# A hybrid decoder step on eight cores: first unit in eight slices of one k, sums of squares taken from x_T on chip

## The chip, the cores and the metric

The kernel runs on the 8 cores of one Trainium2 chip. Its time is the device time of the slowest core, in microseconds (us). The cores exchange nothing: each computes the output of one chunk of 128 tokens of the prompt, and of one of the eight sample sequences.

## What is computed

One layer. `x` is RMS-normalised per token, multiplied by `W_in` (1024 x 4608), and split into the inputs of three branches; their gated outputs are multiplied by `W_out` and added to `x`:

```python
h = x * rsqrt(mean(x*x) + eps) * norm_g
qa, ka, va, ga, xb, gb, qc, kc, vc, gc = split(h @ w_in)
oa = rmsnorm(retention(qa, ka, va))            # 4 heads, linear recurrence over chunks of 128 tokens
ob = rglru(causal_conv4(xb))                   # linear recurrence over all tokens
oc = sliding_window_attention(rmsnorm(qc), rmsnorm(kc), vc)   # window 128, a sink logit
y  = x + concat(oa*silu(ga), ob*silu(gb), oc*silu(gc)) @ w_out
```

There are 1024 prompt tokens of width 1024, and 8 sequences of 4 sample tokens. The root of the norm is one number r per token. It multiplies every product row of that token, so the kernel multiplies the raw `x` and applies r later; `norm_g` is put into `W_in`.

## The kernel before

**Tiling.** A core holds 8 chunks of the prompt (those before the start are zeros): OWN (7) is its own, PREV (6) the one before. Columns of `W_in` come in 9 units of 512 (`UNITS`: kvC, xb, qC, gC, q, gB, gA, k, v), numbered 0 to 8. A unit is 8 slices of k (128 of the 1024 inputs) and arrives as 4 pieces ("w", unit, p) of two slices, 512 KB each. All products are in fp32r in three passes: hi·hi, hi·lo, lo·hi. ScalarE writes the hi part of each piece (`activation` Copy, L950 for x, L962 for w), VectorE then the lo part (L1239, L1245). TensorE multiplies (L527 to L529, `three_pass`). The four sample tokens are multiplied in plain fp32 from the raw piece (`sample_rows`, L578).

**Order of the work.** TensorE runs through steps `hs` = 0 to 61: `main(hs)`, then `sample_rows`, then `side(hs)`. Steps 0 to 3 are unit kvC for OWN (bank `ob`) and PREV (bank `st`), steps 4 to 7 unit xb for chunks 6 and 7, steps 8 and 9 qC, 10 to 13 xb for chunks 0 and 1, 14 and 15 gC, 16 to 19 xb again, 20 and 21 q, 22 and 23 xb, and so on; the output product comes after step 61. `FEED` (L99 to L110) is the order of all pieces as (kind, which, part, due step). SyncE issues their DMAs in this order: 7 ring buffers `raw`, and buffers of their own for the first pieces. ScalarE and VectorE each loop over the steps in the same fixed order: first `side(hs)`, then every piece of FEED due by hs, then (VectorE) `after_pieces(hs)`. An engine that waits in `side` holds all pieces behind it.

**The sums of squares.** For each chunk a piece "t" brings x again in rows (tokens on partitions, `x_rows`, 512 KB), and ScalarE squares it with `accum_out` (L945), which leaves the sum of a token on its partition. The sample tokens' rows come by four small DMAs into a zeroed tile. GpSimd (`token_scale`, L1577 to L1588) makes r = (sum/1024 + eps)^-0.5 of it and the products `sck` with decay tables; `r_set` counts the chunks. For unit xb, whose products have tokens along the free axis, TensorE turns columns of r into rows (`turn_scales`, L647, into PSUM bank `tr`, at steps 7, 9, 15, 21: r67, r01, r23, r45), ScalarE copies them to `tok` (L1072, L1076), VectorE multiplies (`xb_rows`, L1378).

**The attention keys.** ScalarE's `attention_keys` (L986, in `side(4)`) squares the kvC products, scaled by r; GpSimd makes roots (L1606 to L1608, `k_pow`); VectorE's `prompt_keys` (L1505, in `side(6)`, L1509 and L1514) writes v_c and kn out of `st` and `ob`. TensorE's step 8 writes into `st` and so waits for `kn_set` and `vc_set` (L624, L625).

**The start.** x of OWN and PREV arrives whole (`first_x`), with w pieces (0,0) and (0,1) between them; TensorE runs 8 warm-up products (`WARM`, L886) until data is there. `cst` (L504) holds the sample's x, tables and the identity; `ng` is `norm_g`. Once, VectorE cuts the sample's x (L1549 to L1554).

**The steps around 14.** At step 14 VectorE cuts x of the ring for two chunks (L1239), then runs `softplus` (L1263, in `after_pieces(14)`, 28 small linked instructions); at step 16 `softmax_rows` (L1283). TensorE does `att_scores` in `side(15)` after r23.

Of the kernel before, what the change touches and what calls it, by code (L numbers as in the profile page):

```python
# [23 lines left out]
P = 128  # L24
D = 1024
# [65 lines left out]
def ring_block(n):  # L91
# [23 lines left out]
FIRST_W = FEED_AT["w", 0, 0]  # L115
FIRST_ROWS = (OWN, PREV, NCH, 0)
DIRECT = [i for i, (kind, a, b, _) in enumerate(FEED) if (kind == "x" and b is not None) or (kind == "t" and a in FIRST_ROWS)]
RINGED = [i for i in range(len(FEED)) if i not in DIRECT]
MULTIPLIED = [i for i, f in enumerate(FEED) if f[0] in "wo" and f[:2] != ("w", U["xb"])]
# [38 lines left out]
TURNS = ["r67", "r01", "qC", "r23", "q_s", "r45", "q", "gB", "gB_s",  # L158
# [22 lines left out]
CST = {"hs": 0, "tab": KD * 32, "par": KD * 32 + N_TAB, "ident": KD * 32 + N_TAB + N_PAR}  # L181
# [8 lines left out]
def layer(nc, io):  # L190
    with ExitStack() as ctx:
# [1584 lines left out]
```

## Time and profile before

| | |
|---|---|
| median of 3 runs | 269.41 us (268.75 to 272.08) |
| the profiled execution | 269.84 us |
| its span, slowest core (6) | 268.0 us |
| spans of the 8 cores | 265.4 to 268.0 us |
| TensorE busy | 260.5 us, 97% |
| VectorE, ScalarE, GpSimd busy | 168.7, 171.2, 34.0 us |
| read from HBM | 39.64 MB |

The profiled execution's own time is 1.8 us more than the span from its first to its last instruction. All times in rows are of core 6, the slowest, from the start of its span, unless the row's group names another core.

### The profile page before, as it was taken

What the parts mean: (1) busy time and instruction counts of PE and PEld (TensorE: products, weight loads), DVE (VectorE), ACT (ScalarE), POOL (GpSimd) and SP (SyncE); (2) the same over time, 40 slices, a digit from 0 to 9 for tenths busy, and PEclk for the clock granted to TensorE, in tenths of its full rate; (3) what the DMA queues carried; (4) which work ended last, traced back from release to release, by engine and by line L of the source; (5) the groups of instructions that cost most, each with busy time, mean ns of one, the idle gap of its engine ahead of it and who ended that gap; (6) DMA issues with size and microseconds to landing.
All of it is one profiled execution on the core that took longest, in us unless ns stands there. A gap on an engine that the chain in (4) does not pass through costs nothing.

```text
span 268.0 us, 5081 instructions; the slowest of 8 cores (265.4 to 268.0 us)
## 1 busy us (share of the span) xinstructions
PE 260.5 (97%) x1978; PEld 208.8 (78%) x1978; DVE 168.7 (63%) x334; ACT 171.2 (64%) x316; POOL 34.0 (13%) x75
## 2 busy tenths in 40 slices
PE   7599999999999999999999999999999999999995
PEld 6377998998999898887767787676886678677975
DVE  1584495376858889965802569377199918892542
ACT  3676982494797177845669984597945895575400
POOL 1003386203101000040001002010000000000100
PEclk9779999999999999999999999999999999999999
DMA  5999799968928835579960002002120202087012
GB/s 157 298 341 322 232 292 301 326 209 313 282 101 238 306 86 196 190 196 177 332 234 0 0 2 68 10 2 78 40 78 0 82 0 81 8 229 255 2 58 81
DMA packets 13128, 41.56 MB, mean 155 GB/s; under 512 B 1840, under 2 KB 3136, under 8 KB 13104
## 3 DMA queue, kind: packets, MB, share of 16 engines
q1 hardware_dynamic: 11328, 38.45, 45.1%
q0 software_dynamic: 624, 1.84, 3.4%
q10 hardware_dynamic: 1152, 0.94, 1.1%
q8 instruction: 16, 0.26, 0.4%
q14 instruction: 8, 0.07, 0.1%
HBM read 39.64 MB, written 1.84 MB: 155 GB/s over the span
## 4 chain that ended last, share of the span: by engine, by line
PE 84%; ACT 6%; DVE 4%; DMA 3%; issue 1%; SPq 0%; ACTq 0%; DVEq 0%
PE product L527 16%; PE product L528 15%; PE product L529 15%; PE sample L578 5%; DMA raw<-in_w_units 3%; PE gate L723 3%; PE gate L527 2%; PE state L736 2%; PE gate L529 2%; PE gate L528 2%; PE sample L878 2%; PE sample L527 2%; PE sample L528 2%; PE sample L529 2%; PE state L527 1%; PE state L528 1%
## 5 line engine op out<-in xcount | busy, mean ns | idle before, releaser
L1245 DVE SCALAR_TENSOR_TENSOR w<-raw,ng,w 128x512 fp32r<-128x512 f32 x72 | 49.4, 745 | 18.5 <-ACT w L962 18.5
L527 PE MATMUL product<-w,xr_hi 128*128 128x512 f32 x128 | 52.7, 412 | 0.0
L962 ACT ACTIVATE w<-raw,ng 128x512 fp32r<-128x512 f32 x72 | 46.1, 714 | 9.3 <-DMA raw<-in_w_units 6.8
L528 PE MATMUL product<-w,xr_hi 128*128 128x512 f32 x128 | 50.4, 394 | 0.0
L529 PE MATMUL product<-w,xr_lo 128*128 128x512 f32 x128 | 50.4, 394 | 0.0
L527 PE MATMUL product<-xr_hi,w 128*128 128x256 f32 (+1 forms) x112 | 32.8, 293 | 0.0
L527 PEld LDWEIGHTS product<-w,xr_hi 128*128 128x128 f32 x128 | 24.2, 189 | 9.9 <-issue 5.2
L528 PE MATMUL product<-xr_lo,w 128*128 128x256 f32 (+1 forms) x112 | 31.5, 281 | 0.0
L529 PE MATMUL product<-xr_hi,w 128*128 128x256 f32 (+1 forms) x112 | 31.4, 281 | 0.0
L529 PEld LDWEIGHTS product<-w,xr_lo 128*128 128x128 f32 x128 | 24.1, 188 | 5.7
L528 PEld LDWEIGHTS product<-w,xr_hi 128*128 128x128 f32 x128 | 24.1, 188 | 4.6
L527 PEld LDWEIGHTS product<-xr_hi,w 128*128 128x128 f32 x112 | 21.1, 188 | 1.6 <-issue 1.4
L1239 DVE TENSOR_TENSOR xr_lo<-raw,xr_hi 128x1024 fp32r<-128x1024 f32 x11 | 13.3, 1221 | 13.5 <-ACT xr_hi L950 13.5
L528 PEld LDWEIGHTS product<-xr_lo,w 128*128 128x128 f32 x112 | 21.2, 189 | 0.0
L529 PEld LDWEIGHTS product<-xr_hi,w 128*128 128x128 f32 x112 | 21.1, 188 | 0.0
L1254 DVE TENSOR_TENSOR w<-raw,w 128x1024 fp32r<-128x1024 f32 x12 | 14.1, 1222 | 8.6 <-ACT w L980 8.6
L1574 POOL TENSOR_SCALAR stat<-stat 128x1 f32<-128x1 f32 (+2 forms) x14 | 4.3, 307 | 100.2 <-ACT sq_a L1203 32.1
L1595 POOL TENSOR_TENSOR jobs_aa<-jobs_aa,cst 128x3 f32<-128x3 f32 (+1 forms) x12 | 5.2, 436 | 85.5 <-ACT rg L1045 85.5
L1320 DVE SCALAR_TENSOR_TENSOR jobs_cv<-xb,cst,jobs_cv 128x384 f32<-128x384 f32 (+2 forms) x36 | 14.9, 440 | 0.8
L1032 ACT ACTIVATE jobs_aa<-gate,half_b 128x384 f32<-128x384 f32 (+1 forms) x12 | 6.6, 549 | 11.1 <-PE gate L723 11.1
L527 PE MATMUL sample<-w,xr_hi 128*128 128x512 f32 x32 | 13.4, 420 | 0.0
L1034 ACT ACTIVATE ig<-gate,half_b 64x384 f32<-64x384 f32 (+1 forms) x24 | 13.0, 542 | 0.6
(330 smaller groups left out, 510.8 us busy)
## 6 DMA issues: line engine op xcount, KB each, us to landing
raw<-in_w_units SPq DMA_DIRECT2D x36, 512.0 KB, 6.6
raw<-in_w_out SPq DMA_DIRECT2D x12, 512.0 KB, 4.7
raw<-in_x_T SPq DMA_DIRECT2D x11, 512.0 KB, 9.2
raw<-in_x_rows SPq DMA_DIRECT2D x5, 512.0 KB, 9.3
first_x<-in_x_T SPq DMA_DIRECT2D x2, 512.0 KB, 7.1
first_rows<-in_x_rows SPq DMA_DIRECT2D x2, 512.0 KB, 14.5
next_rows<-in_x_rows SPq DMA_DIRECT2D x1, 512.0 KB, 6.2
bias<-in_c_bias POOLq DMA_DIRECT2D x1, 512.0 KB, 10.0
```

The lines of the kernel that those rows point to most:

```text
L527: pe.matmul(out, a_hi, b_hi, start=first, stop=False)
L528: pe.matmul(out, a_hi, b_lo, start=False, stop=False)
L529: return pe.matmul(out, a_lo, b_hi, start=False, stop=last)
L578: mm = pe.matmul(out[32 * g:32 * g + 32, :], h_s[:, k, :], piece[:, kk, g * DH:(g + 1) * DH], start=(k == 0), stop=(k == KD - 1), skip_gro ...
L723: mm = pe.matmul(bank[out, 0:w], wg[rows, f, gate, :], cv[rows, 0:w], start=True, stop=True, skip_group_check=True)
L962: ins = act.activation(w_part(a, 0)[:, k, :], src[:, kk * GW:(kk + 1) * GW], ACT.Copy, scale=ng[:, k:k + 1])
L1032: act.activation(aa[:, 0:w], g0[:, 0:w], ACT.Tanh, bias=half_b[:, f:f + 1], scale=0.5).then_inc(S_["gates_read"], 1)
L1034: act.activation(i[out, 0:w], g1[rows, 0:w], ACT.Tanh, bias=half_b[rows, H + f:H + f + 1], scale=0.5).then_inc(S_["gates_read"], 1)
L1239: ins = dve.tensor_tensor(lo, by_k(src), hi.bitcast(F32), ALU.subtract)
L1245: ins = dve.scalar_tensor_tensor(out=w_part(a, 1)[:, k, :], in0=src[:, kk * GW:(kk + 1) * GW], scalar=ng[:, k:k + 1], in1=w_part(a, 0)[:, ...
L1254: ins = dve.tensor_tensor(wo_part(a, 1), src, wo_part(a, 0).bitcast(F32), ALU.subtract)
L1320: ins = dve.scalar_tensor_tensor(out=dst, in0=src, scalar=w[j], in1=dst, op0=ALU.mult, op1=ALU.add)
```

## The change

- The first unit comes as eight slices ("f", k), each of 128 x 512 of the weights and 128 x 256 of x_T (PREV and OWN); slice 0 also has `norm_g` and the sample's x. ScalarE cuts w then x of a slice, VectorE likewise; TensorE multiplies slice by slice for both chunks (steps 0 to 3, two k each).
- No rows of x are loaded for the sums. A piece "t" is now work without a DMA: ScalarE squares the raw x_T (inputs on partitions) into `squares`, VectorE adds over the 8 k with `tensor_reduce` on a rearranged view (innermost index k, 512 bytes apart, or 1 KB for OWN with PREV, which are one piece of 2048), and TensorE adds over the partitions with a product with a column of ones (`turn_sums`: s67 at step 4, s01 at 9, s23 at 15, s45 at 21). VectorE copies the columns out of `tr` at steps 5, 10, 16, 22. GpSimd then makes the roots for two or three chunks at once (`token_scales`).
- r01, r23 and r45 are turned one step later (10, 16, 22).
- `attention_keys` moves on ScalarE from `side(4)` to `side(5)`, and waits for `r67_set`; POOL's DMAs for the attention tables wait for the first unit; 6 warm-up products in place of 8; buffers are placed anew.

```diff
-FEED = [("x", OWN_X, 0, -1), ("w", 0, 0, -1), ("w", 0, 1, -1), ("x", 0, 0, -1), ("x", OWN_X, 1, 0), ("x", 0, 1, 0), ("w", 0, 2, 0),
-        ("w", 0, 3, 1)]
-FEED += [("w", 1, 0, 2), ("w", 1, 1, 2), ("t", OWN, None, 2), ("t", PREV, None, 3), ("w", 1, 2, 3), ("w", 1, 3, 3), ("t", NCH, None, 3)]
-FEED += [("x", 1, None, 4), ("w", 2, 0, 5), ("w", 2, 1, 5), ("t", 0, None, 6), ("w", 2, 2, 6), ("w", 2, 3, 6), ("t", 1, None, 7),
-         ("x", 2, None, 8)]
-FEED += [("w", 3, p, 11 + p // 2) for p in range(4)] + [("t", 2, None, 12), ("t", 3, None, 13), ("x", 3, None, 14), ("x", 4, None, 14)]
-FEED += [("t", 4, None, 16)] + [("w", 4, p, 17 + p // 2) for p in range(4)]
-FEED += [("t", 5, None, 19), ("x", 5, None, 20), ("x", 6, None, 20)]
+FEED = [("f", k, None, k // 2 - 1) for k in range(KD)]
+FEED += [("w", 1, 0, 2), ("w", 1, 1, 2), ("t", OWN, None, 3), ("w", 1, 2, 3), ("w", 1, 3, 3), ("x", 1, None, 4), ("t", 0, None, 4)]
+FEED += [("w", 2, 0, 5), ("w", 2, 1, 5), ("w", 2, 2, 6), ("w", 2, 3, 6), ("x", 2, None, 8), ("t", 1, None, 8)]
+FEED += [("w", 3, p, 11 + p // 2) for p in range(4)] + [(kind, n - (kind == "t"), None, 14) for n in (3, 4) for kind in "xt"]
+FEED += [("w", 4, p, 17 + p // 2) for p in range(4)] + [(kind, n - (kind == "t"), None, 20) for n in (5, 6) for kind in "xt"]
...
-WARM = 8
+WARM = 6
...
+SUM_TURNS = {"s67": (0, 3, PREV), "s01": (3, 2, 0), "s23": (0, 2, 2), "s45": (3, 2, 4)}
...
+                    for k in (2 * hs, 2 * hs + 1):
+                        pe.wait_ge(S_["act_cut"], feed_index("f", k) + 1)
+                        for bank, n in ((ob, None), (st, 0)):
+                            pe.matmul(bank[:], xr_hi[:, k, x_block(n)], w[0][:, k, :], start=(k == 0), stop=False)
+                        pe.wait_ge(S_["low_cut"], cut_count(feed_index("f", k)))
+                        for bank, n in ((ob, None), (st, 0)):
+                            pe.matmul(bank[:], xr_hi[:, k, x_block(n)], w[1][:, k, :], start=False, stop=False)
+                            mm = pe.matmul(bank[:], xr_lo[:, k, x_block(n)], w[0][:, k, :], start=False, stop=(k == KD - 1))
...
+            def turn_sums(name):
+
+                turn_start(name)
+                at, n, _ = SUM_TURNS[name]
+                pe.wait_ge(S_["ones_set"], 1)
+                pe.wait_ge(S_["summed"], {"s67": 2, "s01": 4, "s23": 6, "s45": 8}[name])
+                for i in range(n):
+                    mm = pe.matmul(tr[:, i:i + 1], sums[:, at + i, :], ones[:], start=True, stop=True, skip_group_check=True)
+                mm.then_inc(S_["turn_done"], 1)
...
-                if hs == 9:
-                    turn_scales("r01", (0, 1))
...
+                for name, at in (("s67", 4), ("s01", 9), ("s23", 15), ("s45", 21)):
+                    if hs == at:
+                        turn_sums(name)
+                for name, at, chunks in (("r01", 10, (0, 1)), ("r23", 16, (2, 3)), ("r45", 22, (4, 5))):
+                    if hs == at:
+                        turn_scales(name, chunks)
...
+                    if a == OWN:
+                        act.activation(squares[:].rearrange("p a (k n) -> p (a k) n", n=2 * P), slices[:, :, FIRST_X:FIRST_NG],
+                                       ACT.Square).then_inc(S_["act_cut"], 1)
+                    else:
+                        act.activation(squares[:, n % 2, :], raw_piece(i - 1), ACT.Square).then_inc(S_["act_cut"], 1)
...
             def attention_keys():
                 act.wait_ge(S_["hs_done"], 4)
-                act.wait_ge(S_["r_set"], 2)
+                act.wait_ge(S_["r67_set"], 1)
...
-                if hs == 4:
-                    attention_keys()
...
                     act.activation(kvr_s[:], sample_part("kvC"), ACT.Copy).then_inc(S_["kvr_s_set"], 1)
+                    attention_keys()
...
+                    if a == OWN:
+                        src = squares[:].rearrange("p a (k n) -> p n (a k)", n=2 * P)
+                    else:
+                        src = squares[:, n % 2, :].rearrange("p (k n) -> p n k", n=P)
...
+                    dve.tensor_reduce(out, src, AX.X, ALU.add).then_inc(S_["summed"], 1)
...
+                for name, at in (("s67", 5), ("s01", 10), ("s23", 16), ("s45", 22)):
+                    if hs == at:
+                        turned(name)
+                        _, n, chunk = SUM_TURNS[name]
+                        dve.tensor_copy(col(SS + chunk, n), tr[:, 0:n]).then_inc(S_["turn_free"], 1)
...
+            def token_scales(name):
+
+                _, n, first = SUM_TURNS[name]
+                pool.wait_ge(*turn_read(name))
+                roots = root(col(RC + first, n), col(SS + first, n), n, D)
...
```

On VectorE the sample's part at `hs == -1` (L1547 to L1554) becomes eight small instructions, after slices 0 and 1: cut of the sample's x, `ng`, the product with it, and the sample's squares and their sum.

## Rows read from the trace of the kernel before

**Rows 1.** The page, busy time, share of the span and instructions

```profile
PE 260.5 (97%) x1978; PEld 208.8 (78%) x1978; DVE 168.7 (63%) x334; ACT 171.2 (64%) x316; POOL 34.0 (13%) x75
```

**Rows 2.** Spans and granted clock, the fastest and the slowest core

```profile
core 2: 265.4 us, clock 1.000
...
core 6: 268.0 us, clock 0.987
```

**Rows 3.** Timeline of TensorE: start, duration, line, tiles, count, [idle before, releaser]

```profile
1.45 6.12 PE L886 MATMUL turn<-tok 128*128 128x256 f32 x16 [1.45 <-DVE tok L1522]
9.50 0.55 PE L527 MATMUL o_sum<-w,xr_hi 128*128 128x512 f32 x1 [1.93 <-DVE w L1245]
```

**Rows 4.** Windows: stretch, length, busy PE PEld DVE ACT POOL, clock, DMA share, GB/s

```profile
10.00:11.00 1.00, 1.00 (x4) 0.81 (x3) 0.02 (x1) 0.98 (x2) 0.00 (x0) 0.50 0.90 207
...
0.00:14.00 14.00, 9.86 (x25) 7.17 (x26) 5.14 (x10) 6.66 (x11) 1.27 (x7) 0.85 0.80 235
14.00:24.00 10.00, 10.00 (x79) 7.45 (x78) 6.95 (x11) 7.35 (x12) 1.31 (x4) 0.87 1.00 330
```

**Rows 5.** Timeline of ScalarE, first x and w piece (1,0)

```profile
5.75 0.63 ACT L950 ACTIVATE xr_hi<-first_x 128x512 fp32r<-128x512 f32 x1 [3.07 <-DMA first_x<-in_x_T]
...
17.91 2.79 ACT L962 ACTIVATE w<-raw,ng 128x512 fp32r<-128x512 f32 x4 [0.98 <-DMA raw<-in_w_units]
```

**Rows 6.** Timeline of TensorE: step 4 starts, r67 and step 8, r01

```profile
27.09 0.39 PE L527 MATMUL product<-xr_hi,w 128*128 128x260 f32 x1
...
40.99 0.54 PE L652 MATMUL turn<-cst,stat 128*128 128x128 f32 x3
41.29 0.48 PE L527 MATMUL state<-w,xr_hi 128*128 128x512 f32 x1
...
46.95 0.38 PE L652 MATMUL turn<-cst,stat 128*128 128x128 f32 x2
```

**Rows 7.** Timeline of ScalarE: a square of a chunk, the first key square

```profile
28.34 1.05 ACT L945 ACTIVATE next_rows<-next_rows 128x1024 f32<-128x1024 f32 x1
...
29.39 0.35 ACT L993 ACTIVATE ga<-state,stat 128x128 f32<-128x128 f32 x1
```

**Rows 8.** Timeline of GpSimd: power of four columns and of one

```profile
31.23 1.04 POOL L1575 TENSOR_TENSOR stat<-stat 128x4 f32<-128x4 f32 x1
...
42.65 0.57 POOL L1575 TENSOR_TENSOR stat<-stat 128x1 f32<-128x1 f32 x1
```

**Rows 9.** Timeline of VectorE, steps 4 to 9

```profile
33.24 2.77 DVE L1245 SCALAR_TENSOR_TENSOR w<-raw,ng,w 128x512 fp32r<-128x512 f32 x4 [0.17 <-ACT w L962]
...
37.23 0.59 DVE L1514 SCALAR_TENSOR_TENSOR kn<-o_sum,stat,gain 128x128 f32<-128x128 f32 x2
37.99 2.74 DVE L1245 SCALAR_TENSOR_TENSOR w<-raw,ng,w 128x512 fp32r<-128x512 f32 x4 [0.16 <-ACT w L962]
...
42.06 0.16 DVE L1377 TENSOR_TENSOR xb<-product,tok 128x4 f32<-128x4 f32 x1 [0.87 <-ACT tok L1072]
...
43.67 1.22 DVE L1239 TENSOR_TENSOR xr_lo<-raw,xr_hi 128x1024 fp32r<-128x1024 f32 x1
```

**Rows 10.** Timeline of VectorE, steps 14 to 16: x, last of softplus, softmax, a reduction

```profile
63.93 2.36 DVE L1239 TENSOR_TENSOR xr_lo<-raw,xr_hi 128x1024 fp32r<-128x1024 f32 x2 [1.76 <-ACT xr_hi L950]
...
71.42 0.17 DVE L1281 TENSOR_SCALAR sp_t<-sp_t 128x4 f32<-128x4 f32 x1
...
73.08 1.21 DVE L1295 TENSOR_REDUCE stat<-sc 128x4 f32<-128x1028 f32 x1
```

**Rows 11.** Timeline of TensorE: before step 14, r23, and small products

```profile
61.98 0.27 PE L808 MATMUL gate<-cst,qn_s 128*128 128x128 f32 x1
...
67.65 0.38 PE L652 MATMUL turn<-cst,stat 128*128 128x128 f32 x2
...
69.60 0.33 PE L674 MATMUL gate<-knT_s,qnT_s 128*128 128x64 f32 x2
...
70.08 0.43 PE L677 MATMUL gate<-cache_kT,qnT_s 128*32 128x128 f32 x8
```

More of the change, by code:

```diff
@@ L111 @@
 RING = 7
-WARM = 8
+WARM = 6
 FEED_AT = {(k, a, b): i for i, (k, a, b, _) in enumerate(FEED)}
 CUT = [i for i, f in enumerate(FEED) if f[0] != "t"]
[L115 to L119, printed above, removed]
+FIRST_X, FIRST_NG, FIRST_XS, FIRST_N = GW, GW + 2 * P, GW + 2 * P + KD, GW + 2 * P + KD + KD * DS
+DIRECT = [i for i, f in enumerate(FEED) if f[0] == "f"]
+RINGED = [i for i, f in enumerate(FEED) if f[0] not in "ft"]
+SQUARES = [f[1] for f in FEED if f[0] == "t"]
+SUMS = {OWN: slice(0, 2), NCH: slice(2, 3), 0: slice(3, 4), 1: slice(4, 5), 2: slice(0, 1), 3: slice(1, 2), 4: slice(3, 4), 5: slice(4, 5)}
+SUM_TURNS = {"s67": (0, 3, PREV), "s01": (3, 2, 0), "s23": (0, 2, 2), "s45": (3, 2, 4)}
+MULTIPLIED = [i for i, f in enumerate(FEED) if f[0] in "fwo" and f[:2] != ("w", U["xb"])]
 def feed_index(kind, a, b=None):
@@ L155 @@
 READ_BY = {"gC": "gc_set", "q": "q_tok_set", "gB": "gb_set", "gA": "ga_set"}
-TURNS = ["r67", "r01", "qC", "r23", "q_s", "r45", "q", "gB", "gB_s",
+TURNS = ["s67", "r67", "s01", "r01", "qC", "s23", "r23", "q_s", "s45", "r45", "q", "gB", "gB_s",
          "k_s", "k_own", "scores", "scores_s", "o_s", "oA_s", "state_s", "oA"]
@@ L224, in layer @@
         w1 = sb("w1", [P, 2, KD * GW], F32R)
+        ones = sb("ones", [P, 1])
         with ExitStack() as r:
-            next_rows = sb("next_rows", [P, 2, D], scope=r)
+            squares = sb("squares", [P, 2, D], scope=r)
+            sums = sb("sums", [P, 5, P], scope=r)
         with ExitStack() as r:
@@ L296, in layer @@
         with ExitStack() as r:
+            sb("under_slices", [P, under + 8 * DH + 2 * DH + 3 * P], scope=r)
+            slices = sb("slices", [P, KD, FIRST_N], scope=r)
+        with ExitStack() as r:
             sb("under_att", [P, under], scope=r)
@@ L368, in x_block, with x_cut, slice_cut @@
             return slice(block * P, (block + 1) * P)
-        def x_cut(t, n, half):
-            ks = slice(0, KD) if half is None else slice(half * KD // 2, (half + 1) * KD // 2)
-            return t[:, ks, x_block(n)]
+        def x_cut(t, n):
+            return t[:, :, x_block(n)]
+        def slice_cut(t, k):
+            return t[:, k, P:3 * P]
         def by_k(t):
@@ L576, in sample_rows @@
                     k = 2 * p + kk
+                    i = feed_index("f", k) if u == U["kvC"] else feed_index("w", u, p)
+                    piece = raw_piece(i)[:, 0:GW] if u == U["kvC"] else raw_piece(i)[:, kk * GW:(kk + 1) * GW]
+                    pe.wait_ge(*arrived(i))
                     for g in range(H):
[L578 removed]
+                        mm = pe.matmul(out[32 * g:32 * g + 32, :], h_s[:, k, :], piece[:, g * DH:(g + 1) * DH],
@@ L1072, in side @@
                     act.activation(tok[:, 0:2 * P + DS], tr[:, 0:2 * P + DS], ACT.Copy).then_inc(S_["turn_free"], 1)
-                for name, at, s in (("r01", 10, 1), ("r23", 16, 2), ("r45", 22, 3)):
+                for name, at, s in (("r01", 11, 1), ("r23", 17, 2), ("r45", 23, 3)):
                     if hs == at:
@@ L1575, in root @@
                 return pool.tensor_tensor(dst, src, col(NH, n), ALU.pow)
[L1577 to L1588 removed]
+            def token_scales(name):
+                _, n, first = SUM_TURNS[name]
+                pool.wait_ge(*turn_read(name))
+                roots = root(col(RC + first, n), col(SS + first, n), n, D)
+                if name != "s67":
+                    link(roots)
+                else:
+                    roots.then_inc(S_["r67_set"], 1)
+                    pool.wait_ge(S_["r67_set"], 1)
+                    pool.tensor_scalar(col(SCQ, H), tab[:, T_QDEC:T_QDEC + H], col(RC + OWN), None, ALU.mult)
+                for chunk in (first, first + 1):
+                    cols = slice(chunk * H, (chunk + 1) * H)
+                    ins = pool.tensor_scalar(sck[:, cols], tab[:, T_DEC + chunk * H:T_DEC + (chunk + 1) * H], col(RC + chunk), None,
+                                             ALU.mult)
+                ins.then_inc(S_["r_set"], n)
             def cut_first(n):
@@ L1599, in _ @@
             link(pool.memset(col(NH, 5), -0.5))
-            pool.memset(next_rows[:, 0, :], 0.0).then_inc(S_["rows_zero"], 1)
+            pool.memset(ones[:], 1.0).then_inc(S_["ones_set"], 1)
             pool.wait_ge(S_["cst_in"], 16)
-            for chunk in (OWN, PREV):
-                token_scale(chunk)
+            token_scales("s67")
             pool.wait_ge(S_["k_sq"], 4)
@@ L1631, in _ @@
             pool.tensor_scalar(col(QCO + 4), col(QCO + 4), col(RC + NCH), None, ALU.mult).then_inc(S_["q_pow"], 1)
-            for chunk in range(2, PREV):
-                token_scale(chunk)
+            token_scales("s23")
+            token_scales("s45")
             pool.wait_ge(S_["hs_done"], XB_DONE)
```

211 lines of the change are left out of this document (85 added, 126 removed).

## The prediction

> **What bounds the kernel now.** I read the busy times first: TensorE works 97% of the span [rows 1], so only its idle time and its work count, and an engine beside it matters where TensorE comes to wait for it. Next the spans of the cores: 265.4 to 268.0 us [rows 2], and the metric is the slowest. Then TensorE's timeline: its idle time lies at the start. The warm-up ends at 7.57, the first product starts at 9.50 [rows 3], and by the windows the granted clock of core 6 then is 0.50, the 1.2 GHz level of the two [rows 4]; it was idle for 1.93 us before that. Step 4 starts at 27.09 on core 6 [rows 6]. Last I read ScalarE and VectorE from 15 to 76 us, because the change gives them a new order there. To learn what TensorE gains, one must ask where it next meets them.
>
> **The start.** Before, 512 KB of x had to land (5.75 [rows 5]) and then a piece of w. Now one slice of 404 KB carries both; a little less than 5.75 is 5.2. Cutting it costs 0.64 for w (four halves in 2.79 with latencies [rows 5]) and 0.4 for 256 columns of x, so TensorE starts at about 6.2, just as six warm-up products end (1.45 + 6/8 x 6.12 = 6.0 [rows 3]). The lo parts come 0.7 later: 0.3 us of wait. After slice 1 VectorE does eight small instructions, some 1.5 us, which makes slice 2 late by 1.1, and slice 1 by 0.3. The work itself is 48 products of 0.235 (half of 0.47 a pair at 2.4 GHz, as in steps 8 and 9: 24 products in 5.66 [rows 6]) = 11.3, and 2.0 for the sample. 6.2 + 11.3 + 2.0 + 1.7 = 21.2, with 0.1 for the start of a bank: step 4 starts at 21.3 in place of 27.09, a lead of 5.8 us. Data isn't the limit: eight slices are 3.17 MB, and 14 us moved 3.29 MB [rows 4], while TensorE needs slice 7 at 19.
>
> **Where the lead goes first: the keys, step 8.** w piece (1,0) landed at 17.91 [rows 5], when 14 x 0.235 + 3.9 x 0.33 = 4.58 MB had moved [rows 4], 0.53 more than was issued up to it. With 4.33 MB issued up to piece (1,1) in the new order (cst is smaller), this lands at 14 + (4.83 - 3.29)/0.33 = 18.7. From there the fixed orders run:
> ScalarE cuts it (1.3) to 20.0 and squares 2048 columns (twice 1.05 less one latency [rows 7], 2.0) to 22.0. VectorE reduces 2048 elements. For 1028 in a row a reduction takes 1.21 [rows 10]: 2.4, to 24.4, which just serves s67 (TensorE is there at 24.2). Then, still ahead of `side(5)`, it has pieces (1,2) and (1,3) (2.8), x (1.2 [rows 9]) and t0 (1.2): 29.6. Only then does it copy the columns of s67 (0.2). GpSimd's three-column root is 0.2 + 0.9 (between 0.57 and 1.04 [rows 8]) + gaps 0.3: `r67_set` at 31.2. ScalarE waits for it in `side(5)`, with w pieces (2,0) and (2,1) behind the wait, and TensorE's step 8 behind these. Key squares 1.4 (four of 0.35 [rows 7]): 32.6; two pieces 2.6: 35.2; VectorE's last half 1.45: 36.65; `prompt_keys` 1.8 (36.01 to 37.82 [rows 9]): `kn_set` at 38.5.
> TensorE gets to step 8 at 21.3 + 13.9 (27.09 to 40.99 [rows 6]) + s67 0.65 + r67 0.3 = 36.15. A sum over partitions costs 0.22 to 0.24 a product: two of 64 columns took 69.60 to 70.08 [rows 11]. So step 8 waits 2.35 us, until 38.5. Before it started at 41.29. A late start up to 2.35 us hides here too, a low clock included.
>
> **Second: s01, step 9.** Steps 8 and 9 last 5.66 [rows 6]: TensorE is at `side(9)` at 44.15. VectorE, from `kn_set` on, has what it did from 37.99 to 44.89 less 0.87 of wait [rows 9], 6.0, and now t1 (1.2) before s01: 45.7. TensorE waits 1.6, then two products 0.45: step 10 at 46.2, and r01, a step later now, adds 0.2. Before, step 10 started at 47.15. Of 5.8 us 0.7 are left.
>
> **Third: s23 and r23, steps 15 and 16.** These cost whatever came before, since TensorE itself releases x of the ring at step 14. VectorE begins at 63.93 with two x in 2.36 [rows 10]. Now t2 and t3 (1.2 each) stand between and behind: 68.7. TensorE was at r23 at 67.65 [rows 11]: 1.1 of wait, 0.45 of s23, the scores 2.65 (to 70.51 [rows 11]) and step 16 (2.95: a quarter of 13.9 less the sample's 2.0 [rows 6]): it wants r23 at 74.8. But its sums are copied by VectorE in `side(16)`, behind `softplus`: 66.29 to 71.59 before [rows 10], to 74.0 now, copy to 74.25, then GpSimd 0.2 + 0.7 + two of 0.3 + gaps 0.3: 76.1. A wait of 1.3. Together 1.1 + 0.45 + 1.3 = 2.9 us later. The softmax behind it is 2.6 later as well, and so still in time for step 18.
>
> **Fourth: s45.** 0.45 of products; VectorE's x and t of step 20 end just before TensorE needs them, and r45 is within 0.2. I take 0.5, bounds 0.45 and 2.
>
> **What costs nothing.** ScalarE squares as many columns as before. The loads that go (9, some 4.2 MB) carried no wait of TensorE's: with the start over it waits for no DMA (97% busy [rows 1]). If that is wrong and they slowed the pieces of unit xb, w (1,1) lands up to 1 us earlier, and steps 8 and 10 with it. GpSimd's later DMAs still have 20 us to the scores.
>
> **Sum.** -0.7 + 2.9 + 0.5 = +2.7 us. From the profiled execution (268.0 of span and 1.8 around it, 269.84) that is 272.5; the median of the runs was 0.4 lower, which gives 272.1. I take 272.3. Core 2 would lose more (265.4 before), as waits for VectorE bring the cores together.
>
> The one cost with no row near it is the reduction that reads one fp32 number every 512 bytes or 1 KB. Lower bound: the 1.21 of a contiguous one [rows 10], perhaps 0.1 less; upper: I allow twice that. I take 1.2, the nearest row.
>
> **Rivals.**
> A, the lead is kept (0.22). If w (1,1) lands and VectorE runs so that kn is set by 36.15 and t1 added by 41.8, the first two waits vanish: -5.8 + 0.65 + 0.45 = -4.7, with steps 15 to 22 as above (+3.4) -1.3: 268.5. With those waits gone too, 266.1. For it: the DMA queues lose 2 MB by step 8. Against: the chain above is work in a fixed order, only its first 18.7 us are loads.
> B, the strided reduction (0.18). If it takes twice as long, OWN adds 2.4, t0 and t1 1.2 each before step 10, t2 and t3 2.4 before r23, t4 and t5 some 2.2 before r45: +9.4, 281.7; at half as long again +4.7, 277. Every tenth over 1.2 counts, since TensorE already waits for this chain at all three places. For it, nothing in rows: they show no such read.
> By the Trainium skill, SBUF — State Buffer, in the section on the DMA port swizzle, SBUF has lines of 16 bytes, and each access that goes to a new line pays a penalty. By that rule every element here pays, and the time would be B's; no row here shows it.
> C, the clock (0.08). The 1.93 us of idle time at the start was followed by 1.2 GHz on core 6 [rows 3, 4], at 0.235 us lost a product. The new wait of 2.35 at step 8 could do the same: 7 us at half clock cost 3.4, of which the wait for s01 hides 1.6: 274.3.
> The forecast as worked out has 0.52.
>
> **Chances.** 2% of 269.4 is 5.4 us, about what a measurement of this kernel can tell from no change: under 264.0 is faster, over 274.8 slower. The forecast's own range is 270.3 to 274.3. A reaches from 266 to 268.5, and little of it lies under 264: faster 0.05. B, a part of C and the upper end of the forecast are slower: 0.23. The rest, 0.72, is no change. The range 266.0 to 279.0 takes in A and the milder half of B.
>
> **What would show it.** In the profile after: TensorE's step 4 at 21 to 22 us; a wait at step 8 for VectorE's kn of about 2 us; one before s01 of 1.6 and before s23 of 1.1, for tensor_reduce; one before r23 of 1.3, for GpSimd; reductions of 1.2 and 2.4 us; spans of the cores within 1.5 us; cores at 2.4 GHz through steps 0 to 3. Wrong would be: no wait at step 8 (A), reductions near 2.4 and 4.8 (B), a clock of 0.50 after step 8 on the slowest core (C), or a TensorE that starts products after 8 us.

## The result, and the profile after

| | kernel before | changed kernel |
|---|---|---|
| median of 4 runs | 270.36 us (268.75 to 272.08) | 283.76 us (282.20 to 284.06) |
| ratio, 95% interval | | 1.048 [1.040, 1.057] |
| profiled execution, its slowest span | 269.84, 268.0 us | 284.06, 282.3 us (core 3) |
| spans of the cores | 265.4 to 268.0 us | 275.8 to 282.3 us |

The change makes the kernel 4.8% slower; the forecast was 272.3 us. In some executions of several kernels below, pairs of cores ran at a granted clock of 0.81 for some 160 us (the kernel of experiment 10 in three of four executions on one chip and in none of six on another), so every number is from the other executions, or from the other cores.

The page of the changed kernel, where [rows 1] has the busy times of before:

```profile
PE 265.8 (94%) x1992; PEld 213.4 (76%) x1992; DVE 184.5 (65%) x355; ACT 169.2 (60%) x309; POOL 29.8 (11%) x65
...
HBM read 35.26 MB, written 1.84 MB: 131 GB/s over the span
...
PE 66%; DVE 15%; ACT 8%; DMA 5%; issue 2%; SPq 2%; POOL 1%; ACTq 0%; DVEq 0%; POOLq 0%
```

TensorE is busy 5 us longer and idle 9 us longer (16.5 us of the span in place of 7.5). VectorE has 16 us more to do, and 15% of the chain that ended last, where it had 4%. VectorE's new work, by shape (line, operation, out<-in, count, busy us, mean ns, idle before):

```profile
L1232 DVE TENSOR_REDUCE sums<-squares 128x128 f32<-128x1024 f32 x6 | 11.7, 1955 | 0.0
L1232 DVE TENSOR_REDUCE sums<-squares 128x256 f32<-128x2048 f32 x1 | 3.8, 3767 | 0.4 <-ACT squares L933 0.4
...
L1297 DVE TENSOR_REDUCE stat<-sc 128x4 f32<-128x1028 f32 x1 | 1.2, 1211 | 0.0
```

The 16 us are the seven reductions. The third row is the same operation on as many numbers, but neighbours: 1.21 us, as in [rows 10]. The new one takes 1.96 us for 1024 and 3.77 for 2048, where neighbours take 1.21 and 2.29 (experiment 1): 1.6 times. TensorE's waits on core 3 (what waits <- for whom: us in all, times, longest):

```profile
PE turn L629 <- DVE sums L1232: 6.6, 3, 2.4
PE turn L637 <- POOL sck L1604: 2.4, 1, 2.4
PE state L513 <- DVE kn L1521: 2.2, 1, 2.2
```

These three are new, 11.2 us together. TensorE's timeline on core 3 places them (start, duration, [idle before <- releaser]); it answers to [rows 3] and [rows 6]:

```profile
6.05 0.58 PE L576 MATMUL o_sum<-w,xr_hi 128*128 128x512 f32 x1
...
21.34 0.39 PE L513 MATMUL product<-xr_hi,w 128*128 128x260 f32 x1
...
26.91 0.80 PE L629 MATMUL turn<-ones,sums 128*128 128x1 f32 x6 [2.42 <-DVE sums L1232]
38.57 0.54 PE L637 MATMUL turn<-cst,stat 128*128 128x128 f32 x3
41.31 0.50 PE L513 MATMUL state<-w,xr_hi 128*128 128x512 f32 x1 [2.19 <-DVE kn L1521]
49.02 0.58 PE L629 MATMUL turn<-ones,sums 128*128 128x1 f32 x4 [1.89 <-DVE sums L1232]
...
53.90 0.38 PE L637 MATMUL turn<-cst,stat 128*128 128x128 f32 x2
...
74.24 0.98 PE L629 MATMUL turn<-ones,sums 128*128 128x1 f32 x4 [2.33 <-DVE sums L1232]
...
110.59 0.40 PE L637 MATMUL turn<-cst,stat 128*128 128x128 f32 x2 [2.37 <-POOL sck L1604]
```

Products start at 6.05 (9.50 before) and step 4 at 21.34 (27.09 before): the lead of 5.75 us is there. It is the lead over core 6, whose clock had been low at the start (0.987 over the span, which is 3.5 us). Over the other cores of before it is smaller from the outset; the smallest, 2.5 us, is over core 2:

```profile
23.84 0.39 PE L527 MATMUL product<-xr_hi,w 128*128 128x260 f32 x1
```

Step 8 then starts at 41.31 on core 3, where before it started at 41.29 on core 6: the waits for s67 and kn (2.42 and 2.19 us) have eaten 4.6 us of the lead, and the products for s67 and small differences between the steps the rest. After s01 step 10 starts at 49.46, 2.3 us behind before's 47.15, and s23 and r45 come after that. What TensorE waits for is in VectorE's timeline:

```profile
22.99 3.77 DVE L1232 TENSOR_REDUCE sums<-squares 128x256 f32<-128x2048 f32 x1 [0.39 <-ACT squares L933]
26.68 2.73 DVE L1249 SCALAR_TENSOR_TENSOR w<-raw,ng,w 128x512 fp32r<-128x512 f32 x4
29.32 1.22 DVE L1245 TENSOR_TENSOR xr_lo<-raw,xr_hi 128x1024 fp32r<-128x1024 f32 x1
30.46 1.99 DVE L1232 TENSOR_REDUCE sums<-squares 128x128 f32<-128x1024 f32 x1
32.36 0.15 DVE L1396 COPY stat<-turn 128x3 f32<-128x3 f32 x1
```

The copy of s67's three columns at 32.36 is the door to the keys; 1.4 us of the first reduction over the forecast's and 0.8 us of the second stand right ahead of it.

The clock is the other part. Windows of core 3 behind the waits of s01, s23 and r45 (stretch, length, busy PE PEld DVE ACT POOL, granted clock, DMA share, GB/s):

```profile
49.00:56.00 7.00, 6.98 (x47) 7.00 (x48) 1.90 (x7) 3.18 (x13) 4.00 (x10) 0.76 0.47 174
74.00:84.00 10.00, 9.76 (x54) 8.57 (x55) 7.54 (x34) 0.15 (x1) 1.50 (x4) 0.66 0.10 41
104.00:114.00 10.00, 7.63 (x79) 7.26 (x79) 9.79 (x19) 2.91 (x7) 3.06 (x4) 0.88 0.34 108
```

A mean of 0.76 over 7 us is a part at 2.4 and a part at 1.2 GHz. The products after s01 show the change of level:

```profile
49.90 0.28 PE L513 MATMUL product<-xr_hi,w 128*128 128x256 f32 x1
50.01 0.34 PE L514 MATMUL product<-xr_lo,w 128*128 128x256 f32 x1
50.15 0.41 PE L515 MATMUL product<-xr_hi,w 128*128 128x256 f32 x1
50.36 0.41 PE L513 MATMUL product<-xr_hi,w 128*128 128x256 f32 x1
```

They follow each other by 0.12 us before and by 0.21 after, until 53.5. TensorE isn't idle there; it had been idle for 1.89 us shortly before. Core 0 had waits of the same length for s01 and s23 (1.89 and 2.33 us) and kept its clock behind both. Its low stretch is behind s67, where it had waited for 1.72 us, and where core 3, after 2.42 us, has none:

```profile
26.00:33.00 7.00, 6.85 (x45) 6.88 (x46) 5.77 (x8) 1.22 (x2) 0.97 (x2) 0.76 0.88 280
...
49.00:56.00 7.00, 7.00 (x79) 6.87 (x82) 2.49 (x8) 4.52 (x16) 4.02 (x10) 1.00 0.51 172
74.00:84.00 10.00, 9.03 (x101) 8.22 (x100) 6.03 (x23) 4.35 (x13) 1.50 (x4) 1.00 0.01 2
```

So the length of the wait alone does not decide it. A low stretch behind s67 is also nearly free, as the wait at step 8 is then shorter (0.69 us on core 0, 2.19 on core 3); behind s01, s23 and r45 it is paid. The cores differ in how often this hits them, and so in their spans:

```profile
core 0: 276.6 us, clock 0.992
...
core 3: 282.3 us, clock 0.976
```

### The profile page after: what moved, and what is told of

Read it like the earlier page. It is cut to its first block, busy times and chain, and to the rows that moved or that the text cites. A ratio compares the mean times of both kernels' runs of the same rounds, so it can differ in the third digit from the quotient of the medians.

```text
span 282.3 us, 5094 instructions; the slowest of 8 cores (275.8 to 282.3 us)
## 1 busy us (share of the span) xinstructions
PE 265.8 (94%) x1992; PEld 213.4 (76%) x1992; DVE 184.5 (65%) x355; ACT 169.2 (60%) x309; POOL 29.8 (11%) x65
## 4 chain that ended last, share of the span: by engine, by line
PE 66%; DVE 15%; ACT 8%; DMA 5%; issue 2%; SPq 2%; POOL 1%; ACTq 0%; DVEq 0%; POOLq 0%
PE product L513 14%; PE product L514 13%; PE product L515 12%; DVE sums L1232 5%; DMA raw<-in_w_units 5%; PE gate L708 3%; DVE w L1249 3%; PE sample L564 3%; PE state L721 2%; PE sample L863 2%; PE sample L513 2%; DVE xr_lo L1245 2%; PE sample L514 2%; PE sample L515 2%; PE gate L513 2%
## 5 line engine op out<-in xcount | busy, mean ns | idle before, releaser
L1249 DVE SCALAR_TENSOR_TENSOR w<-raw,ng,w 128x512 fp32r<-128x512 f32 x64 | 43.7, 743 | 18.3 <-ACT w L960 18.3
L960 ACT ACTIVATE w<-raw,ng 128x512 fp32r<-128x512 f32 x64 | 40.6, 715 | 2.9 <-DMA raw<-in_w_units 1.5
L513 PE MATMUL product<-xr_hi,w 128*128 128x256 f32 (+1 forms) x112 | 34.5, 308 | 0.0
L514 PE MATMUL product<-xr_lo,w 128*128 128x256 f32 (+1 forms) x112 | 33.1, 296 | 0.0
L515 PE MATMUL product<-xr_hi,w 128*128 128x256 f32 (+1 forms) x112 | 33.0, 294 | 0.0
L513 PEld LDWEIGHTS product<-xr_hi,w 128*128 128x128 f32 x112 | 22.8, 203 | 1.8 <-issue 1.6
L515 PEld LDWEIGHTS product<-xr_hi,w 128*128 128x128 f32 x112 | 22.8, 204 | 0.0
L514 PEld LDWEIGHTS product<-xr_lo,w 128*128 128x128 f32 x112 | 22.7, 203 | 0.0
L1245 DVE TENSOR_TENSOR xr_lo<-raw,xr_hi 128x1024 fp32r<-128x1024 f32 x11 | 13.4, 1220 | 11.0 <-ACT xr_hi L948 11.0
L1588 POOL TENSOR_SCALAR stat<-stat 128x2 f32<-128x2 f32 (+4 forms) x9 | 2.9, 321 | 129.5 <-DVE stat L1396 88.2
L1232 DVE TENSOR_REDUCE sums<-squares 128x128 f32<-128x1024 f32 (+1 forms) x7 | 15.5, 2214 | 0.4 <-ACT squares L933 0.4
L1337 DVE SCALAR_TENSOR_TENSOR jobs_tt<-ig,jobs_tt 128x384 f32<-128x384 f32 x4 | 2.2, 558 | 17.2 <-ACT rg L1040 17.2
L513 PE MATMUL sample<-w,xr_hi 128*128 128x512 f32 x32 | 13.4, 418 | 0.0
```

The lines of the kernel that those rows point to most:

```text
L513: pe.matmul(out, a_hi, b_hi, start=first, stop=False)
L514: pe.matmul(out, a_hi, b_lo, start=False, stop=False)
L515: return pe.matmul(out, a_lo, b_hi, start=False, stop=last)
L960: ins = act.activation(w_part(a, 0)[:, k, :], src[:, kk * GW:(kk + 1) * GW], ACT.Copy, scale=ng[:, k:k + 1])
L1232: dve.tensor_reduce(out, src, AX.X, ALU.add).then_inc(S_["summed"], 1)
L1245: ins = dve.tensor_tensor(x_cut(xr_lo, a), by_k(src), x_cut(xr_hi, a).bitcast(F32), ALU.subtract)
```

## The experiments

Two theories and a rival. **S**: the price of the reductions (forecast 1.2 us, measured 1.96) makes the waits that the forecast hadn't. **K**: such waits cost a second time, because the clock falls behind them on some cores. **R**: the four extra turns, the later r turns or the slices' start cost by themselves.

**1. The reduction reads neighbours**, eight that lie in a row in place of eight that lie apart, as many of them as before; this leaves the right norm out.

```diff
-src = squares[:].rearrange("p a (k n) -> p n (a k)", n=2 * P)
+src = squares[:].rearrange("p a (m k) -> p (a m) k", k=KD)
...
-src = squares[:, n % 2, :].rearrange("p (k n) -> p n k", n=P)
+src = squares[:, n % 2, :].rearrange("p (m k) -> p m k", k=KD)
```

> The changed kernel, but the seven reductions of VectorE read eight neighbouring numbers in place of eight that lie 512 bytes (1 KB for OWN with PREV) apart; instruction count, sizes and waits are the same. The sums are then those of other numbers than a token's squares, so this kernel leaves the right norm out. Theory S (the stride is what costs): reductions fall from 1.95 to about 1.15 us and from 3.77 to 2.3; TensorE's waits for sums, kn and sck fall from 11.7 to about 6.5 us, the clock no longer falls in steps 10 to 22, and the time is 272 us (ratio to before 1.01). Rival F (the form costs: short runs of eight, whatever their stride): reductions stay at 1.95 and 3.77 and the time at 284 us.

Measured: 273.02 us in one execution, cores 269.7 to 271.2, all at a clock of 0.998 or more; the kernel before on this chip 269.99. Core 0 of the profiled execution, by shape, and its waits:

```profile
L1232 DVE TENSOR_REDUCE sums<-squares 128x128 f32<-128x1024 f32 x6 | 7.3, 1210 | 0.0
L1232 DVE TENSOR_REDUCE sums<-squares 128x256 f32<-128x2048 f32 x1 | 2.3, 2289 | 0.4 <-ACT squares L933 0.4
```

```profile
PE turn L629 <- DVE sums L1232: 2.1, 2, 1.2
PE turn L637 <- POOL sck L1604: 1.8, 2, 1.0
...
PE state L513 <- DVE kn L1521: 1.2, 1, 1.2
```

With the reduction at the price of the forecast the time is within 0.7 us of the forecast (272.3). The kernel is 3.0 us over the one before on the same chip, where the changed kernel was 13.4 over it: the view alone, with nothing else in the kernel changed, is worth some 10 of the 13.4 us. Even at the forecast's price, then, the change gains nothing.

**2. Three additions in place of the reduction** (1024, 512 and 256 columns wide for the pair, half of that for one chunk).

```diff
...
-dve.tensor_reduce(out, src, AX.X, ALU.add).then_inc(S_["summed"], 1)
...
+for half in (m // 2, m // 4):
+    link(dve.tensor_tensor(sq[:, 0:half], sq[:, 0:half], sq[:, half:2 * half], ALU.add))
+dve.tensor_tensor(out, sq[:, 0:m // 8], sq[:, m // 8:m // 4], ALU.add).then_inc(S_["summed"], 1)
```

> The changed kernel, but VectorE adds the eight k by three tensor_tensor additions of halves (512, 256 and 128 columns in a row; 1024, 512, 256 for OWN with PREV) in place of one strided tensor_reduce. Theory S: 1.4 us a chunk and 2.4 for the double one by the durations of tensor_tensor of these sizes (0.69 for 512, 0.42 for 256, 0.3 for 128), time about 273 us. Rival F' (adding on VectorE costs what it costs, two operands a step): over 1.9 a chunk, time 282 us or more.

Of this kernel there is no whole time to compare, only the spans of four cores: 272.3, 273.7, 272.5 and 273.5 us. The additions for one chunk take 0.68 + 0.43 + 0.29 = 1.40 us, and core 0 waits 2.8, 2.3 and 1.2 us for sums, scales and keys. That is between experiment 1 and the changed kernel, nearer to 1, as the durations are.

**3. ScalarE writes the squares in the order in which the reduction reads them**, so that VectorE has neighbours.

```diff
...
-act.activation(squares[:, n % 2, :], raw_piece(i - 1), ACT.Square).then_inc(S_["act_cut"], 1)
+act.activation(squares[:, n % 2, :].rearrange("p (m k) -> p k m", k=KD), by_k(raw_piece(i - 1)), ACT.Square).then_inc(S_["act_cut"], 1)
...
```

The first square, of the pair, is changed in the same way, and VectorE reads as in experiment 1.

> ScalarE writes the squares in the order in which the reduction then reads neighbours (result as the reference's). Theory S (stride of the reduction's reads is its price): reduction back at 1.2 and 2.3 us as in the run with neighbours. If ScalarE's scattered write costs nothing (1.05 us a square of 1024), time 273 as there. Rival W (a scattered write costs ScalarE what the scattered read cost VectorE, 1.6 times, 1.7 us): every sum 0.6 us later, first one 1.2 later, time 275 to 277.

```profile
L936 ACT ACTIVATE squares<-raw 128x1024 f32<-128x1024 f32 x6 | 13.4, 2239 | 0.0
L1232 DVE TENSOR_REDUCE sums<-squares 128x128 f32<-128x1024 f32 x6 | 7.3, 1217 | 3.0 <-ACT squares L936 3.0
```

VectorE's reduction is back at 1.22 us, but ScalarE's square went from 1.05 to 2.24: rival W, and more than it said. There is no whole time here either; four cores span 276.5 to 278.8 us, where those of the changed kernel span 275.8 to 282.3. Core 1, at a clock of 1.000, has 276.5, no better than the changed kernel's best. The scatter costs on either engine.

**4. Every reduction of experiment 1 issued twice**, so that it reads neighbours and yet takes longer than the strided one.

```diff
+link(dve.tensor_reduce(out, src, AX.X, ALU.add))
 dve.tensor_reduce(out, src, AX.X, ALU.add).then_inc(S_["summed"], 1)
```

> Neighbours' reading as in the run at 273.0, but every reduction issued twice, so 2.42 us per 1024 and 4.6 per 2048 (leaves the right norm out). Theory S-duration (only the time on VectorE counts, not the pattern of its reads): waits and clock as in the changed kernel or somewhat worse, as 2.42 is over 1.96: 284 to 288 in all, undisturbed cores 277 to 281. Rival P (strided reads slow something beside them, the other engines' reads of SBUF): time clearly under the changed kernel's, 275 to 279.

Measured: 287.67 us, 1.064 [1.060, 1.069] of the kernel before; the cores of the profiled execution span 282.7 to 284.8 us. Rival P falls: the time on VectorE is enough for the waits, whatever the pattern of its reads. No core is in the 277 to 281 us that the expectation had for cores at full clock, as none kept it. Core 0's waits (1.1 us for kn beside them), and its windows:

```profile
PE turn L629 <- DVE sums L1233: 8.0, 4, 3.4
PE turn L637 <- POOL sck L1605: 2.8, 1, 2.8
```

```profile
26.00:33.00 7.00, 6.68 (x43) 6.71 (x44) 6.37 (x9) 1.22 (x2) 0.34 (x2) 0.76 0.88 266
48.00:55.00 7.00, 5.49 (x34) 5.51 (x35) 2.09 (x4) 2.17 (x11) 3.74 (x10) 0.76 0.60 177
72.00:82.00 10.00, 6.64 (x30) 5.15 (x29) 9.08 (x34) 1.55 (x3) 0.87 (x2) 0.66 0.30 96
```

With longer waits the cores' clocks are 0.970 to 0.988, in the changed kernel 0.976 to 0.994.

**5. Squares and reductions left out**, a fill and a square of one column in their place; the four extra turns stay. The norms are constants.

```diff
-act.activation(squares[:, n % 2, :], raw_piece(i - 1), ACT.Square).then_inc(S_["act_cut"], 1)
+act.activation(squares[:, n % 2, 0:1], raw_piece(i - 1)[:, 0:1], ACT.Square).then_inc(S_["act_cut"], 1)
...
-dve.tensor_reduce(out, src, AX.X, ALU.add).then_inc(S_["summed"], 1)
+dve.memset(out, 8.0).then_inc(S_["summed"], 1)
```

> Leaves out the squares and their reductions (a short fill of the sums by VectorE and a square of one column by ScalarE stand for them), and keeps the four extra turns, their order and the slices' start; the norms are constants. Theory S (the reductions, and what the clock loses behind their waits, are the whole loss): no wait of TensorE for sums, the wait for the keys' norm gone, clock 1.00 on an undisturbed core, and the time of the version that keeps the rows' loads, 267 to 268. Rival R (the four extra turns and the later r turns cost by themselves): waits for sck of 1 us or more at r01, r23 or r45 remain, and the time stays at 270 or above.

Measured: 266.15 and 266.32 us, ratio 0.985 [0.977, 0.994]. On core 0 there is one wait for sums and none for keys or scales:

```profile
PE turn L629 <- DVE sums L1227: 0.2, 1, 0.2
```

R falls: the turns cost their own 2.3 us and next to no wait. Of the changed kernel's time (282.8 us on this chip, experiment 9) 16.6 us hang on the squares and their reduction, ScalarE's part and VectorE's together; by experiment 1 some 10 of them are the order in which VectorE reads.

**6. Work for TensorE in the waits**: eight products of no use (fp32, identity by identity) ahead of s67, s01, s23, s45 and r45, to see what the clock does when it isn't idle.

```diff
+def fill(n):
+    pe.wait_ge(S_["cst_in"], 16)
+    for _ in range(n):
+        pe.matmul(tr[:, 3 * P:], ident[:], ident[:], start=True, stop=True, skip_group_check=True)
...
+                fill(8)
...
+                if name == "r45":
+                    fill(8)
```

> The changed kernel with eight fp32 products of the identity with itself, of no use, put in front of each wait for s67, s01, s23, s45 and r45 (about 1.8 us of work each; the result is not used). Theory K (the 1.2 GHz stretches of steps 10 to 22 follow from TensorE's idle time at these waits): granted clock 1.00 but for what the unfilled wait at step 8 causes, so up to 6.8 us of the low clock's price come back on the slowest core, against 1 to 3 us of fillers that stick out (s45 has no wait to hide in): 279 to 281 us. Rival (clock falls for another reason, or only useful idle time matters): same low stretches, 284 to 288 us.

Measured on six cores: 277.2 to 279.1 us, at clocks of 0.994 to 1.000. The slowest has come down from 282.3 to 279.1, the fastest has gone up from 275.8 to 277.2, as the fill isn't free. Core 4 behind s01 and s23:

```profile
48.00:55.00 7.00, 7.00 (x63) 7.00 (x62) 1.51 (x4) 3.18 (x13) 3.67 (x9) 1.00 0.49 162
72.00:82.00 10.00, 8.43 (x68) 7.63 (x67) 9.00 (x35) 1.14 (x3) 1.50 (x4) 1.00 0.20 59
```

The clock stays at 2.4 GHz there. Core 4 (0.994) has one low stretch, behind its wait of 2.25 us at step 8, which nothing fills. K holds: without idle time at these places the stretches at 1.2 GHz are gone.

**7. Only the first reduction reads neighbours** (2.3 in place of 3.8 us), to see which reduction matters. The right norm of two chunks is left out.

> The first reduction of 2048 alone reads neighbours (2.3 in place of 3.8 us); the six of 1024 stay strided at 1.96. Leaves the right norm out for two chunks. Theory: each wait ends at VectorE, so s67's wait of 2.4 us goes to some 0.9 and the lead that is left there is lost again at s01, whose end hangs on VectorE's own row of work: undisturbed cores within 1.5 us of the changed kernel's 275.8 to 276.6, the slowest core below its 282.3 only by what the clock keeps (279 to 282). Rival (the first reduction is the cause of most): cores at 272 to 273.

Measured: 281.61 us twice, cores of the profiled execution 275.3 to 279.8; the changed kernel stands at 282.8 to 283.8. On core 1 (276.2 us) the wait before s67 is gone and the others are there:

```profile
24.58 0.72 PE L629 MATMUL turn<-ones,sums 128*128 128x1 f32 x6
...
38.67 0.50 PE L513 MATMUL state<-w,xr_hi 128*128 128x512 f32 x1 [1.99 <-DVE kn L1521]
46.38 0.58 PE L629 MATMUL turn<-ones,sums 128*128 128x1 f32 x4 [1.85 <-DVE sums L1232]
```

The first reduction is worth 1 to 2 us; most of the loss is in the six of 1024, so the rival falls. The expectation was wrong in one place: against core 3 of the changed kernel (49.02) s01 starts 2.6 us earlier, behind a wait of the same length (1.85, there 1.89). The lead isn't lost at s01, because VectorE's row of work up to it starts at the keys and comes earlier with them.

**8. The softplus behind step 16**, out of the way of r23's sums.

```diff
-                if hs == 14:
+                if hs == 16:
```

> The changed kernel with the VectorE softplus of the gates moved from behind step 14 to behind step 16, so that it no longer stands between the sums of r23 and their use. Prediction's step (r23 waits for scales 1.3 us behind the softplus): that wait, about 1.0 us on a core at 2.4 GHz, goes to 0.3 or less and the time falls by 0.7 to 1.0, to about 282.9. Rival: the clock after the s23 wait is low there and hides the r23 wait in slower products, so nothing changes (283.8).

Measured: 283.58 us beside 282.73 of the changed kernel on the same chip. The wait before r23 is gone (core 1; r23 runs at 77.47 with none), as the prediction's step said, but another has come 5 us later, for `xb`, as long as the one removed:

```profile
82.72 0.39 PE L513 MATMUL product<-xr_hi,w 128*128 128x256 f32 x1 [1.02 <-DVE xb L1380]
```

So the gain of 0.7 to 1.0 isn't there. On core 1 that isn't for the rival's reason: VectorE has the work to do in this stretch, wherever it stands. On the slowest core, which sets the time, it is: there the changed kernel has no wait before r23 that could go (core 3, whose clock is low behind s23; its only wait for scales is the one before r45).

**9. The changed kernel again**, beside experiments 3, 5 and 8.

> The changed kernel once more, beside the three below. Expected: 283.8 again, 4.8% over the kernel before, with the reductions of 1024 at 1.96 us and of 2048 at 3.8 us, and a sum of some 11 to 12 us of waits for sums, keys' norms and scales in TensorE's chain. If the +13 us had been one chip's, it would be missing here.

Measured: 1.047 [1.038, 1.055] of the kernel before, 282.73 and 282.85 us, reductions of 1.96 and 3.85 us. The result isn't one chip's.

**10. The slices' start alone**: the first unit in slices, the sums from loads of x in rows as before.

```diff
 FEED = [("f", k, None, k // 2 - 1) for k in range(KD)]
...
+FEED += [("w", 1, 0, 2), ("w", 1, 1, 2), ("t", OWN, None, 2), ("t", PREV, None, 3), ("w", 1, 2, 3), ("w", 1, 3, 3), ("t", NCH, None, 3)]
...
+                if kind == "t":
+                    return io["x_rows"][a]
```

> The first part of the change alone: first unit in eight slices, 6 warm-up products, sample x and norm_g in slice 0, but the sums of squares from loads of x in rows as in the kernel before, at the same places of the feed. Theory (the sums cost it, the slices alone gain): step 4 at 21.5 us in place of 27.1 on the slowest core, kn_set still at about 37.5 by ScalarE's and VectorE's order, so step 8 waits some 2 us, step 10 at 44.8 in place of 47.1; no wait at steps 15 to 22, clock 1.00 after the start; 267.5 us, ratio 0.99 (0.98 to 1.00). Rival L (the lead is kept whole): 264.5 us, ratio 0.98. Rival D (the slices themselves cost something later, by the DMA queue or the new places of buffers): 270 us or more.

> The slices' start alone once more, sums of squares from the loads of x in rows as before. Expected: 267.3 against 270.4 of the kernel before, 0.985 to 0.99, all cores between 264 and 266 us; that is a gain within 2%. Rival: the earlier value was one lucky execution, and it comes out within 1 us of before.

Measured: 267.28 us at first (269.99 of before beside it), and again in six runs 267.94 us (267.33 to 268.47), 0.991 [0.988, 0.993] of the kernel before, cores 264.2 to 265.5 at full clock. It is the fastest kernel of the case that leaves nothing out, by 2.8 us over the one before (270.7 on that chip), which is less than 2%. The time is the expected one, but not by the expected step: step 8 starts at 37.49 on core 0 without the wait of 2 us for kn. In the profile of the kernel before, the slowest core is the one at 0.987; in the second profile here all are at 0.998 or more, so part of the gain is that no core falls behind by its clock at the start. This version reads 39.5 MB again, and has 2.1 us of waits that experiment 5 hasn't, on core 0 of the first profile (other cores wait up to 1.4 us for the pieces of w):

```profile
PE sample L574 <- ACT kvr_s L1053: 0.9, 1, 0.9
PE sample L574 <- DMA raw<-in_w_units: 0.7, 2, 0.4
PE turn L637 <- POOL sck L1570: 0.5, 1, 0.5
```

**11. The same with eight warm-up products.**

> The run above with eight instead of six warm-up products at the start (as in the kernel before). The first slice's products wait for the warm-up: two products of 0.45 us at the low clock, at most 0.9 us later, so 267.3 to 268.2. If the density of work in the first 12 us sets how a core's clock behaves afterwards, this changes it; expected: no difference.

Measured: 268.33 us, 0.992 [0.990, 0.995] of the kernel before: it can't be told from the 0.991 with six, as expected.

**The account.** Take core 0 of experiment 5 as the floor (264.4 us, less its 0.2 of wait for sums). Add the waits for sums, scales and keys, and for the clock (1 - mean granted clock) x span, since a stretch at half clock loses half of itself:

| core | floor | waits | clock | sum | span |
|---|---|---|---|---|---|
| neighbours (1), core 0 | 264.2 | 2.1 + 1.8 + 1.2 = 5.1 | 0 | 269.3 | 269.6 |
| additions (2), core 0 | 264.2 | 2.8 + 2.3 + 1.2 = 6.3 | 0.006: 1.6 | 272.1 | 272.5 |
| turned squares (3), core 1 | 264.2 | 6.5 + 3.4 + 1.5 = 11.4 | 0 | 275.6 | 276.5 |
| changed kernel, core 0 | 264.2 | 5.9 + 3.4 + 0.7 = 10.0 | 0.008: 2.2 | 276.4 | 276.6 |
| changed kernel, core 3 | 264.2 | 6.6 + 2.4 + 2.2 = 11.2 | 0.024: 6.8 | 282.2 | 282.3 |
| twice (4), core 0 | 264.2 | 8.0 + 2.8 + 1.1 = 11.9 | 0.030: 8.5 | 284.6 | 284.1 |

Every sum is within 0.9 us of the span, and so it is for the other cores of these executions; in experiment 9 it misses by up to 1.4, in experiment 8 by up to 2.2, of which 1.0 is the wait for `xb` that it leaves out. So the slowest core's 18 us over the floor are 11.2 of waits and 6.8 of clock.

## Why the prediction was wrong

The forecast (272.3 us, its range 266.0 to 279.0) missed; 283.76 us were measured. Two terms of the sum were wrong: the price of the reduction, and the clock, which stood at nothing in the sum.

- **The start: right.** Step 4 at 21.34 us, forecast 21.3; products from 6.05, forecast 6.2; clock at 2.4 GHz through steps 0 to 3.
- **The step that failed first is "I take 1.2, the nearest row", the price of the reduction.** The prediction named it as the one cost without a row near it, gave it bounds from 1.1 to twice 1.2, and took the low end. It measured 1.96 and 3.77 us. By the prediction's own sentence "every tenth over 1.2 counts" this is B: 9.4 us for twice, and so 0.63 x 9.4 = 5.9 us for 1.63 times, 278.2. Sized right, the working would have given 278, just inside the range.
- **The second is the clock, which takes the time out of the range.** C said that a wait of 2.35 us could bring 1.2 GHz, once, at step 8, for 274.3 in all, with 0.08. It and B were priced apart. But TensorE waited five times for 1.9 to 2.4 us on the slowest core, near C's length, and paid 6.8 us for three low stretches, none of them at step 8. B and C are one case: 278.2, plus 6.8 for the clock, less 1.1 because the waits of core 3 were 11.2 us where the forecast's 6.35 and B's 5.9 make 12.3, is 283.9. The 6.8 and the 11.2 are read from the result, so this shows where the time went, not that it could be forecast.
- **B's own figure, 281.7, is near the measured time by luck.** Its condition, twice 1.2 us, is that of experiment 4 (2.42 us), and there 287.67 us were measured: the waits of core 0 are 6.8 us longer than in experiment 1, where B had 9.4, and the clock costs 8.5.
- **The waits came at the forecast's places, but for the last.** With the reduction at 1.21, on core 0 of experiment 1: s67 no wait, as forecast; step 8 1.16 (forecast 2.35), s01 1.21 (1.6), s23 0.85 (1.1), r23 0.96 (1.3), r45 0.82 (next to nothing, in the 0.5 for s45). In all 5.0 against 6.35 forecast; on core 1 of the same execution 6.2. kn was set on core 0 1.1 us earlier than the 38.5 worked out. In the changed kernel r45's is one of the longest waits (2.37 us on core 3), and the sum had 0.5 for the whole fourth place.
- **Experiment 1's 273.0 meets the forecast in part by luck.** Two misses offset each other: the waits of core 0 are 1.4 us shorter than forecast, but the time goes by the slowest core, whose span (271.2) is 0.7 over the forecast's 270.5, and which waits for 6.2 us in the profiled execution. The forecast's spans within 1.5 us are there (269.7 to 271.2); in the changed kernel they spread over 6.5 us.
- **Rival A fell**: the lead is lost, even at the low price. Without squares and reductions (experiment 5) the time is 266.2, where A's least was 266.1.
- **"What costs nothing"**: nearly so. Experiment 10 keeps the loads that the change removes, and is 1.1 to 1.8 us behind experiment 5, which has 2.3 us of turns that 10 hasn't. So loads and squares with their waits cost 10 some 4 us at most; of this, waits for a transfer of w are 0.7 us on the core shown and 1.4 at most, and none of TensorE's waits in experiment 5 is for a transfer. No run takes the loads away alone, so their own price stays open.
- **The rule of the Trainium skill** (SBUF — State Buffer, section "Door 1: The DMA port swizzle (why [64,N] ≈ [32,N])": an access that crosses to a new line of 16 bytes pays a penalty) was weighed in rival B, with 0.18. The runs agree with it in kind: 1.96 against 1.21 us for the same count on VectorE, and 2.24 against 1.05 on ScalarE's write. It spoke of exactly the access whose price no row had, and earned B more than that.
- The chances: 0.23 for slower, 0.72 for no change. With a cost that three waits hang on, open by a factor of two, more than half belonged to the upper side.

## What to carry to other kernels

A view that makes the innermost index jump can change the price of an operation (1.6 times here), though it looks like mere notation: look for a row of the trace with that pattern, and if there is none, carry the upper bound through the whole sum beside the lower. Where the engine that bounds a kernel waits several times for one engine's fixed row of work, a cost there is paid at each place, and waits of about 2 us can cost half as much again in clock (6.8 beside 11.2 us on the slowest core here). Two rivals that share a cause belong in one case, not in two. And a change that does two things is two changes: here the slices' start gains 1% alone, and the sums on chip lose 6%.

## What the runs showed of the hardware

- VectorE's `tensor_reduce` over fp32 numbers 512 bytes or 1 KB apart: 1.96 us for 1024 and 3.8 for 2048 a partition; over neighbours 1.21 and 2.29. Three additions that do the same for 1024: 1.40 us.
- ScalarE's `activation` of 1024 that writes single fp32 numbers 32 bytes apart: 2.24 us, against 1.05 in a row. That is 1.19 us more, where VectorE's scattered read of as many cost 0.75 more.
- Waits of TensorE were followed by a stretch at 1.2 GHz on some cores and not on others in one execution (mean clocks from 0.976 to 0.994): in the changed kernel 1.89 us before s01 on core 3 but not on core 0, and 1.11 us before s67 on core 1 (0.76 over 26 to 33 us) but not 2.42 us on core 3. Core 1 of experiment 3 had waits up to 2.7 us and stayed at 1.000. What decides between them stays open; with work in the gaps the stretches were gone, but for one behind an unfilled wait.
